# Reordering the streamed-cache stage of a hybrid decoder step: query layout, sorts, unit copies, value blocks, turned weights, head selection

**Profile.** One profiled execution on the slowest core, in us unless ns is written; L12 is line 12 of the kernel. 1 busy time (PEld: TensorE's weight loads), 2 busy tenths in 40 slices (PEclk: granted clock), 3 DMA queues, 4 the chain that ended last, 5 costly groups with the idle time before them and its releaser, 6 DMA issues.

```text
span 993.5 us, 13461 instructions
## 1 busy us (share of the span) xinstructions
PE 872.9 (88%) x5482; PEld 500.2 (50%) x5482; DVE 322.9 (33%) x703; ACT 219.5 (22%) x506; POOL 136.7 (14%) x153
## 2 busy tenths in 40 slices
PE   7989989999987989889988999889878877787886
PEld 3445456766573456665555555444434443444443
DVE  3262242524646984736451111111101111111110
ACT  1031131212326774541010111011101010111101
POOL 0000227531000020210000111111111011101101
PEclk9999999899999999999888999999999999999999
DMA  9723837535053000028698999999999999999995
GB/s 374 317 71 74 230 100 280 179 139 173 19 179 130 1 1 1 1 80 343 261 385 341 417 417 413 416 417 412 420 416 420 412 414 414 409 420 416 417 412 218
DMA packets 68166, 272.11 MB, mean 274 GB/s; under 512 B 14784, under 2 KB 31103, under 8 KB 42687
## 3 DMA queue, kind: packets, MB, share of 16 engines
q1 hardware_dynamic: 52647, 241.60, 60.6%
q0 software_dynamic: 8784, 25.42, 8.0%
q10 hardware_dynamic: 6672, 4.20, 1.4%
HBM read 264.65 MB, written 19.10 MB: 286 GB/s over the span
## 4 chain that ended last, share of the span: by engine, by line
PE 30%; DMA 24%; SPq 8%; DVE 3%; issue 2%; ACT 2%; POOL 1%; POOLq 0%; DVEq 0%; ACTq 0%
PE ps L2424 9%; DMA room<-in_w_up 8%; SPq L2274 5%; PE ps L2451 5%; DMA w_b<-in_w_up 3%; PE ps L1979 3%; PE ps L1553 3%; DMA w_a<-in_w_up 3%; DMA room<-in_w_down 3%; DMA w_a<-in_w_gate 3%; SPq L2278 3%; DMA spare<-in_w_gate 3%; PE ps L1461 1%; PE ps L1479 1%; PE ps L1507 1%
## 5 line engine op out<-in xcount | busy, mean ns | idle before, releaser
L2424 PE MATMUL ps<-room 128*64 128x256 f32 x800 | 97.5, 392 | 29.9 <-DMA room<-in_w_up 18.7
L2610 ACT ACTIVATE room<-ps,slot_w 64x512 f32<-64x512 f32 x63 | 43.0, 683 | 278.0 <-PE ps L2451 277.6
L2424 PEld LDWEIGHTS ps<-room 128*64 128x64 f32 x800 | 56.9, 140 | 66.7 <-DMA room<-in_w_up 26.6
L2331 POOL DMA_INDIRECT out_y<-room,halves x32 | 45.8, 1432 | 290.1 <-ACT room L2610 276.4
L2424 PE MATMUL ps<-w_a,room 128*64 128x256 f32 x576 | 69.7, 392 | 16.6 <-DMA w_a<-in_w_up 9.1
L2424 PE MATMUL ps<-w_b,room 128*64 128x256 f32 x576 | 67.5, 383 | 15.5 <-DMA w_b<-in_w_up 9.5
L512 PE MATMUL ps<-w_b,room 128*128 128x454 f32 x192 | 75.3, 544 | 1.0 <-ACT w_a L440 1.0
L2424 PEld LDWEIGHTS ps<-w_a,room 128*64 128x64 f32 x576 | 41.1, 140 | 42.7 <-DMA w_a<-in_w_up 13.6
L1041 PE MATMUL ps<-room,w_a 128*128 128x378 f32 x192 | 62.5, 483 | 0.0
L2515 DVE SCALAR_TENSOR_TENSOR room<-room,ps 128x256 f32<-128x256 f32 x32 | 13.5, 422 | 150.4 <-ACT room L2602 150.4
L2424 PEld LDWEIGHTS ps<-w_b,room 128*64 128x64 f32 x576 | 40.1, 137 | 40.1 <-DMA w_b<-in_w_up 14.4
(11 more groups left out here) (390 smaller groups left out, 1242.1 us busy)
## 6 DMA issues: line engine op xcount, KB each, us to landing
room<-in_w_down SPq DMA_DIRECT2D x26, 1024.0 KB, 28.7
room<-in_w_gate SPq DMA_DIRECT2D x25, 1024.0 KB, 28.2
room<-in_w_up SPq DMA_DIRECT2D x25, 1024.0 KB, 28.0
w_a<-in_w_gate SPq DMA_DIRECT2D x18, 1024.0 KB, 27.4
w_a<-in_w_up SPq DMA_DIRECT2D x18, 1024.0 KB, 28.5
w_a<-in_w_down SPq DMA_DIRECT2D x18, 1024.0 KB, 27.8
w_b<-in_w_gate SPq DMA_DIRECT2D x18, 1024.0 KB, 27.4
w_b<-in_w_up SPq DMA_DIRECT2D x18, 1024.0 KB, 27.8
```

The source lines that it names most:

```text
L2331: pool.indirect_dma_start(out=O["y"], out_offset=bass.IndirectOffsetOnAxis(ap=self.halves[0:CAP, n:n + 1].bitcast(U32), axis=0), in_=yb[ow ...
L2424: ins = nc.tensor.matmul(ps[h * CAP:h * CAP + CAP, bank, 0:FH], xT[:, n // 2 % 2, k, CAP * slot:CAP * slot + CAP], w[k // 4][:, k % 4, h * ...
L2610: ins = nc.scalar.activation(yb[own(n), 512 * a:512 * a + 512], ps[half, 6 + n % 2, :], ACT.Copy, scale=self.slot_w[half, n:n + 1])
```

**Old kernel.**

| | before |
|---|---|
| median of three runs | 997.88 us |
| profiled execution | 995.33 us, span 993.5 us |
| PE busy | 872.9 us (88%) |
| DVE, ACT, POOL busy | 322.9, 219.5, 136.7 us |
| granted TensorE clock, mean | 0.97 |
| chain that ended last | PE 30%, DMA 24%, SPq 8%, DVE 3% |
| queue of the weights (q1) | 241.60 MB, 60.6% of 16 engines' span |

**Task.**

```python
past = kv_pool[page_table].reshape(b, -1, N_KV_SLOTS, NSA_KV_HEADS, HEAD_DIM)     # 8 x 1024 cached rows
kc, vc, kc_end, ks, vs = nsa_context(jnp.concatenate([past, rows4], axis=1), p)   # compressed blocks
#   compress: blocks of 32 rows, stride 16:  gelu(flat @ w1) @ w2, for keys (q=0) and values (q=1)
o = gates0 * softmax(q kc) vc  +  gates1 * softmax(q k_sel) v_sel  +  gates2 * softmax(q kw) vw
o_mem = softmax(qm k_mem) v_mem                                                    # 4 heads over 256 rows
```

**Patch.** On VectorE the layout of the queries goes ahead of the first sequence's copies, and the value copies of that sequence behind the scaling of the small weights. GpSimd sorts two halves and then asks for two. Of three sequences (0, 3 and 6) ScalarE copies six units of eight in place of five or four. ScalarE copies the whole of the sequence `b` before the second tanh, and VectorE its first four units before the second GELU. `blocks_k` and `blocks_v` come one sequence later. Two of the four copies of turned weights go from ScalarE to VectorE, with a semaphore of their own (`pTw_ready`). The selection of heads writes four quarters of the partitions of one bank instead of columns of two banks.

```diff
-        bank_of = [(4, 5, 2, 6, 0, 1, 3, 4)[n] if n < early else (5, 2, 4)[(n - early) % 3] for n in range(NUNIT)]
-        on_act = [n in (0, 2, 4, 5, 6) if n < early else n % 2 == 0 for n in range(NUNIT)]
+        bank_of = [(4, 5, 2, 6, 0, 1, 3, 2)[n] if n < early else (4, 2, 5)[(n - early) % 3] for n in range(NUNIT)]
+        mostly = (ORDER[0], ORDER[4], ORDER[7])
+        on_act = [u in (0, 2, 4, 5, 6, 7) if s in mostly else u % 2 == 0 for s in ORDER for u in range(units[s])]
...
+        def sample_heads(c):
+            return self.o_s[:, :].rearrange("p (a c d) -> p a c d", a=3, c=4)[:, :, c, :]
+        def quadrant(c):
+            return ps[32 * c:32 * c + NB, 4, 0:192].rearrange("p (a d) -> p a d", a=3)
...
# VectorE: query layout first
             dve.wait_ge(self.heads_done, self.heads_all)
-            out(0)
             dve.wait_ge(zeroed, 6)
-            (gate clamp, scaled w2pad and w2)
             dve.wait_ge(small_in_psum, 1)
             nc.vector.tensor_copy(kTn[:, :, :], cmp_[:, 48:64].rearrange("p (a b) -> p a b", a=2))
...
             ins.then_inc(q_ready, 1)
+            out(0, values=False)
+            (gate clamp, scaled w2pad and w2)
+            for hf in range(2):
+                take_vs(0, hf)
...
                 gelu(j, 0)
                 out(a)
+                out(b, 0, 4)
                 gelu(j, 1)
-                out(b)
+                out(b, 4)
+                out(c, 0, 4)
                 keep_k(j)
                 keep_v(j)
-                out(c)
+                out(c, 4)
...
             peak(3, 64, tops[:, 0:17], "smax")
+            dve.wait_ge(pT_in_psum, 1)
+            nc.vector.tensor_copy(late[:, 1568:1824], ps[:, 5, 0:256])
+            nc.vector.tensor_copy(nw[:, 1, :], ps[0:NB, 5, 384:448]).then_inc(pTw_ready, 1)
...
# GpSimd
-            for i in range(5, 8):
-                ask(i)
+            ask(5)
+            ask(6)
+            sort(4)
+            ask(7)
...
-            for i in range(6, len(HALVES)):
-                sort(i)
-                if i + 4 < len(HALVES):
-                    ask(i + 4)
+            sort(6)
+            ask(10)
+            for a in range(7, len(HALVES), 2):
+                sort(a)
+                sort(a + 1)
+                for i in (a + 4, a + 5):
+                    if i < len(HALVES):
+                        ask(i)
...
# ScalarE
                 tanh(j, 0)
                 out(a)
+                out(b)
                 tanh(j, 1)
-                out(b)
                 out(c)
...
-            act.wait_ge(pT_in_psum, 1)
-            nc.scalar.copy(late[:, 1568:1824], ps[:, 5, 0:256])
-            nc.scalar.copy(pTc[0:NC_S, :], ps[0:NC_S, 5, 256:320])
+            act.wait_ge(pTw_ready, 1)
             nc.scalar.copy(late[:, 1824:1888], ps[:, 5, 448:512])
-            nc.scalar.copy(nw[:, 1, :], ps[0:NB, 5, 384:448]).then_inc(pT_ready, 1)
+            nc.scalar.copy(pTc[0:NC_S, :], ps[0:NC_S, 5, 256:320]).then_inc(pT_ready, 1)
...
# TensorE
+                if j in (5, 8):
+                    blocks_k(j // 3 - 1)
+                    blocks_v(j // 3 - 1)
                 for u in range(4, units[s]):
                     turn(s, u)
...
-                if j in (4, 7):
-                    blocks_k(j // 3 - 1)
-                    blocks_v(j // 3 - 1)
...
-            pe.wait_ge(pT_ready, 1)
+            pe.wait_ge(pTw_ready, 1)
...
-            for n, (src, bank, wide) in ((1, (om, 5, 256)), (0, (oa, 4, 128))):
-                for c in range(H if n == 0 else MH):
-                    for u in range(2):
-                        ins = nc.tensor.matmul(ps[0:NB, bank, 64 * c:64 * c + 64], self.c(C_SEL + NB * (8 * u + c), NB), v, ...)
+            for src, heads_of, at_col, wide in ((om, range(MH), 128, 256), (oa, range(4), 0, 128), (oa, range(4, H), 64, 128)):
+                for u in range(2):
+                    for c in heads_of:
+                        ins = nc.tensor.matmul(ps[32 * (c % 4):32 * (c % 4) + NB, 4, at_col:at_col + 64], self.c(C_SEL + NB * (8 * u + c), NB), v, ...)
```

More of the change, by code:

```diff
@@ L632, in stream @@
         win_taken, sel_taken, page_known = S("win_taken"), S("sel_taken"), S("page_known")
+        pTw_ready = S("pTw_ready")
         ps, z = self.ps, self.z
@@ L699, in take_vs, with out @@
                                       self.half_at(i)[:, :, :, 384:512].rearrange("p c t d -> p (c t) d")).then_inc(vs_ready, 1)
-            def out(s):
-                for u in range(units[s]):
+            def out(s, upto=0, to=None, values=True):
+                for u in range(upto, units[s] if to is None else to):
                     if not on_act[first[s] + u]:
@@ L706, in out @@
                         nc.vector.tensor_copy(target(s, u), turned_unit(s, u)).then_inc(out_d, 1)
-                        if s < NB and u in (3, 7):
-                            take_vs(s, u // 4)
+                    if s < NB and u in (3, 7) and values:
+                        take_vs(s, u // 4)
             def gelu(j, q):
@@ L750, in vector @@
             ins.then_inc(q_ready, 1)
+            out(0, values=False)
+            nc.vector.tensor_scalar(gat[:, :], z[0:NB, smp, G0:G0 + 24], -80.0, None, ALU.max).then_inc(gclamp, 1)
+            dve.wait_ge(w_in_, 16)
+            nc.vector.tensor_scalar(w2pad[:, 0, 0:64], w2[:, 0, :], 0.5, None, ALU.mult)
+            nc.vector.tensor_scalar(w2pad[:, 1, 64:128], w2[:, 0, :], 0.5, None, ALU.mult)
+            nc.vector.tensor_scalar(w2[:, 1, :], w2[:, 1, :], 0.5, None, ALU.mult)
+            for hf in range(2):
+                take_vs(0, hf)
             dve.wait_ge(gexp, 1)
@@ L830, in vector @@
             nc.vector.tensor_copy(oa, win0[:, 0:256]).then_inc(oT_ready, 1)
-            dve.wait_ge(os_in_psum, 1)
-            nc.vector.tensor_copy(self.o_s[:, 0:512], ps[0:NB, 4, :])
+            dve.wait_ge(os_in_psum, 4)
+            for c in range(2):
+                nc.vector.tensor_copy(sample_heads(c), quadrant(c))
         def sync(sp):
@@ L903, in gpsimd @@
                 nc.gpsimd.tensor_copy(XT[q][:, 2, 0, :, 32:34], self.pe_pos[:, q, :].rearrange("p (a r) -> p r a", r=8)).then_inc(pe_ready, 1)
-            for i in range(5, 8):
-                ask(i)
+            ask(5)
+            ask(6)
+            sort(4)
+            ask(7)
             pool.wait_ge(gsig, 1)
             pool.dma_start(self.gate_dram, gat[:, :]).then_inc(gate_out, 16)
-            sort(4)
+            sort(5)
             ask(8)
-            sort(5)
             ask(9)
@@ L982, in scalar @@
             nc.scalar.copy(om, ps[:, 0, :]).then_inc(om_ready, 1)
-            act.wait_ge(os_in_psum, 1)
-            nc.scalar.copy(self.o_s[:, 512:768], ps[0:NB, 5, 0:256])
+            act.wait_ge(os_in_psum, 4)
+            for c in range(2, 4):
+                nc.scalar.copy(sample_heads(c), quadrant(c))
         def tensor(pe):
@@ L1150, in tensor @@
             nc.tensor.matmul(hid[0:NB, 256:320], self.c(C_S8, NB, 64), dgn[:, 0, :], start=True, stop=True).then_inc(pT_in_psum, 1)
+            pe.wait_ge(pT_ready, 1)
             for j in range(2):
@@ L1170, in tensor @@
                     ins.then_inc(o_in_psum, 1)
-            for n, (src, bank, wide) in ((1, (om, 5, 256)), (0, (oa, 4, 128))):
-                if n == 1:
+            for src, heads_of, at_col, wide in ((om, range(MH), 128, 256), (oa, range(4), 0, 128), (oa, range(4, H), 64, 128)):
+                if src is om:
                     pe.wait_ge(om_ready, 1)
-                else:
+                elif at_col == 0:
                     pe.wait_ge(oT_ready, 1)
-                for c in range(H if n == 0 else MH):
-                    for u in range(2):
-                        v = src[:, wide * u + (64 * (c % 2) if n == 0 else 64 * c):][:, 0:64]
-                        ins = nc.tensor.matmul(ps[0:NB, bank, 64 * c:64 * c + 64], self.c(C_SEL + NB * (8 * u + c), NB), v, start=(u == 0), stop=(u == 1))
-            ins.then_inc(os_in_psum, 1)
+                for u in range(2):
+                    for c in heads_of:
+                        v = src[:, wide * u + (64 * c if src is om else 64 * (c % 2)):][:, 0:64]
+                        ins = nc.tensor.matmul(ps[32 * (c % 4):32 * (c % 4) + NB, 4, at_col:at_col + 64], self.c(C_SEL + NB * (8 * u + c), NB), v, start=(u == 0), stop=(u == 1))
+                        if at_col == 64 and u == 1:
+                            ins.then_inc(os_in_psum, 1)
         st.close()
```

**Predicted.** Between 139 and 282 us TensorE's queue was taken to bound the stage. Waits 8.8 us, minus 1 given back, plus 1.6 from head selection and 2 from the clock: about 11 of 998 us, so 987 us, range 978 to 996.

**Effect.** New time over old: 0.9898, so faster.

The changed kernel takes 986.51 us (median of 11 runs, 983.36 to 993.21) beside 995.92 us (991.74 to 1003.46) of the kernel before: a ratio of 0.9898, 95% interval 0.9877 to 0.9919, about 10 us.

The account below looks back on a forecast made before the run.

Parts of the forecast that it names:

- most of the 8.8 us of waits that the trace listed would go: TensorE's streaming-stage waits for sorts (3.1), unit copies (2.4), query layout (2.1) and turned weights (1.2 us) would mostly vanish.
- The waits for the sorts: TensorE's 3.1 us waiting for GpSimd; two sorts in a row would get ahead of the asks between them.
- the layout first wins its 2.1 us: TensorE's 2.1 us wait for the query layout would go, since VectorE does the layout first.
- about 1 us is given back: Loss of about 1 us: VectorE's copies of the second sequence still stand behind the small weights' arrival.
- ScalarE's copies ahead of the tanh win their wait: TensorE's 2.4 us wait for ScalarE's unit copies would go, as they no longer queue behind the second tanh.
- the value blocks one sequence later cost nothing and take a wait away: Moving the value blocks one sequence on would be free and remove a wait from TensorE's queue; no size given.
- the clock gives 2 us back: Granted clock of 0.89 between 170 and 190 us would recover, there and at the like place near 230 us: 2 us.
- four quarters take about 1.2 us in place of 2.85, a gain near 1.6: Selection of heads: scores in different column groups run together, so 2.85 us becomes about 1.2, a gain near 1.6 us.
- the 1.2 us named: TensorE's 1.2 us wait for turned weights, expected mostly to go because VectorE is idle when they arrive.
- a microsecond won here is one at the end: Behind the stage come a barrier and weight fetches at points the mixing reaches, so stage gains should reach the end.
- The rival by which the experts' weights hand everything back: Experts, bound by weights' DMA, return the 11 us as transfers collide elsewhere: about 997 us; within 1% had chance 0.46.

Follow-up runs that it names:

- the kernel before with the new end alone: Kernel before plus only the turned weights split between VectorE and ScalarE and the heads chosen in four quarters: 993.7 us, ratio 0.9957 to the kernel before.

**Why the prediction came out at the right time, and which of its steps did not hold.**

**The main cause.** TensorE runs through the streaming stage 11.5 us faster (144.03 to 132.56 us), because it waits less and, more than that, because its clock is no longer at the lower of its two levels behind those waits. The parts, from the two traces, come to 11.4 us. Waits in the stage fell by 4.0 us. The same instructions ahead of the third compression took 6.0 us less of TensorE's time: 1.50, 2.83 and 1.71 us in the stretches ahead of the first, second and third compression, whose granted clock went from 0.90, 0.84 and 0.92 to 1.00 (2.4 GHz; in a dip TensorE runs at 1.2). The selection of heads gave 1.4 us.

That the clock is a cost of its own was shown in the kernel before: with nothing changed but a 2.0 us wait filled with work that is thrown away, the second of these stretches fell from 21.07 to 18.69 us, although the data came no earlier. For the first stretch the gain is not one of fewer waits: they add up to 3.73 us in place of 3.87, and 1.5 of its 1.64 us are clock. Why the clock stays up there behind a wait of 2.23 us is not shown.

**That most of the 8.8 us of waits that the trace listed would go: wrong.** Of the 8.8 us, 4.4 are left. With 1.1 us of a new wait (below), and 0.7 us of a wait that the forecast did not count and that went too, the term is 4.0 us, where 7.8 were forecast. The waits for the sorts, of which most were to go, rose from 3.1 to 3.7 us: the long one moved from the second half of sequence 3 (2.0 us) to the first half of sequence 4 (1.5 us), and the one before the prompt's half grew from 1.1 to 2.2 us, since TensorE arrives earlier. The sort in sequence 4 stands behind four indirect requests of GpSimd, about 1.3 us from one to the next (180.35 to 185.25 us). At the prompt's half the order of GpSimd's work no longer sets the start: it stands idle for 0.97 us until the load of those rows has landed, 6.5 us after its issue.

```profile
152.36 1.33 POOL L873 COPY xg<-w_b 128x512 f32<-128x512 f32 x2 [0.97 <-DMA w_b<-out_kv_p]
```

The pairs of sorts still matter: with the single sorts put back into the changed kernel TensorE waited 8.6 us for them and the stage took 8.1 us more in the trace (5.5 us by the medians).

**That the layout first wins its 2.1 us, and that about 1 us is given back: both came, but the sort behind them took the rest.** The layout's wait went. TensorE waits 1.10 us for VectorE's copies of the second sequence, which stand behind 1.41 us that VectorE waits for the small weights:

```profile
147.54 0.19 DVE L756 TENSOR_SCALAR room<-room 128x64 f32<-128x64 f32 x1 [1.41 <-DMA room<-in_w_cmp]
```

The sort before the prompt's half then cost 1.1 us more, which the sum did not have. With the layout put back behind the first copies and the scaling of the small weights, the slow products came back (eight transposes took 1.97 us in place of 1.09), 0.9 us of waits went, and the stage took only 0.57 us more. A wait followed by another one in a row is worth only what the second leaves.

**That ScalarE's copies ahead of the tanh win their wait: right.** 2.4 us of wait became 0.4; with the tanh ahead again the stretch between the second and third compression was back at 20.69 us from 16.99.

**That the value blocks one sequence later cost nothing and take a wait away: the first held, the second in another way.** TensorE does not wait in front of the later blocks. In the kernel before it did not wait there either; the move keeps away a wait that the new order of the copies would bring. With the blocks and the even copies put back TensorE waited 4.2 us for the GELU, and the stage took 4.6 us more.

**That the clock gives 2 us back: the term was mis-sized.** It gave 6.0. Most of that lies in three dips: 1.5 us at the start (the first scores and eight transposes, 3.54 to 2.03 us), 2.2 in the second stretch (4.95 us against 2.78 for the same work at full clock, and 0.6 more in the transposes just ahead of it) and 1.6 in the third (4.42 against 2.78). The forecast took the loss of one slice of 20 us (a mean clock of 0.89 between 170 and 190 us, 2.2 us) for two places. That slice ends inside the first of the two dips, which goes on into the next one (0.93), the second dip has a slice of its own (0.89 from 230 to 245 us), and the dip at the start (0.96 in two slices) was left out. The Trainium skill's page "TensorE: Matmul & The Clock Gate", in Part 1 on the HAM clock gate, says that a monitor of TensorE's recent activity sets its clock to half or full; the trace agrees, with transposes at 1.06 us behind a wait that take 0.60 elsewhere.

**That four quarters take about 1.2 us in place of 2.85, a gain near 1.6: nearly.** Up to the copy it is 1.47 in place of 2.89 us, a gain of 1.4; 0.28 us of the 1.47 is a wait for VectorE's copy. The Trainium skill's page "TensorEngine Tiling (Array Packing)", under Key Properties, says that different tiles of the array can load weights and multiply in parallel; the trace agrees, with 16 products (32 records) in 0.63 us, where 24 products (48 records) took 2.85 us in one quarter. The turned weights gave 1.0 of the 1.2 us named.

**That a microsecond won here is one at the end: nearly.** 11.5 us at the stage became 9.7 in the span; 1.1 of them went to a slower clock in the prompt's attention. The rival by which the experts' weights hand everything back did not happen: the first long wait for them on the chain that ended last (27.3 us in both kernels) was over 9.6 us earlier.

So the forecast gain of 11 us met a measured one of about 10 by luck, through two errors that cancelled: 3.8 us too much from waits (7.8 against 4.0), 4.0 too little from the clock (2 against 6.0).

**What to carry to other kernels.**

A wait of TensorE costs itself and the slow products behind it: here the clock's part (6.0 us) was larger than the waits' (4.0 us), so look at the durations behind each wait and not only at its length. Before counting a wait as won, look at what the engine would reach next: the layout's 2.1 us was worth 0.6, because a sort stood right behind it. Look also at what the producer itself waits for: at the prompt's half GpSimd stood idle for 0.97 us before its sort, until the rows were there. A move that delays one producer (the tanh) may need a move of its consumer (the blocks), or the wait changes its place: with the blocks back early, and the copies even again, TensorE waited 4.2 us in front of them.

**What the runs showed of the hardware that was not expected.**

Waits of like length did not always bring the clock down. In these traces it fell behind waits of 1.79, 1.95, 2.01, 2.11, 2.40, 2.62 and 4.25 us, and stayed at full speed behind 1.56 and 1.68 us and behind the changed kernel's own 2.23 us, shown below. In the kernel before with the new end alone, a wait of the same 2.23 us, the one for the query layout, was followed by the first scores at 1.06 us each.

```profile
153.84 1.06 PE L1022 MATMUL ps<-consts,xg 128*128 128x128 f32 x8 [2.23 <-POOL xg L873]
...
154.83 0.62 PE L1077 MATMUL ps<-room 128*32 128x512 f32 x1
```

Part of the gain therefore rests on where the waits fall, which no run here took apart. In the same way the end of the stage, from the third compression on, took 39.85 us at a granted clock of 1.00 in two kernels (the kernel before with the new end alone, and the changed kernel with the tanh put ahead again) and 41.31 us at 0.95 in the changed kernel, for the same instructions.

Products in four column quarters ran together, as forecast, also where all of them write one bank: 24 products (48 records) need 1.05 us of TensorE's time there, in place of 2.85 us in one quarter.
